# Dilated attention on TensorE: one item at a time, or two items per step

## The chip, the cores and the metric

The kernel runs on one core of a Trainium2 chip. The metric is device time in microseconds (us) of one execution; three runs of the kernel before took 3434.31, 3437.24 and 3439.19 us. All inputs and outputs are float32.

## The reference

Two sequences of 512 and 1024 tokens (1536 tokens together, width 1024) go through one encoder layer: a projection, attention and a state-space scan side by side, an output projection with a layer norm, and an expert-choice feed-forward with a second layer norm. Only the attention matters here. It has 8 heads of 64 columns and three dilated windows, merged by their log-sum-exp:

```python
DILATED_PATTERNS = ((128, 1), (512, 4), (2048, 16))
...
for window, dil in DILATED_PATTERNS:
    o_i, l_i = dilated_window_attention(q, k, v, window, dil)   # softmax over a band of keys
    outs.append(o_i); lses.append(l_i)
wts = jax.nn.softmax(jnp.stack(lses, axis=0), axis=0)
attn = jnp.sum(wts[..., None] * jnp.stack(outs, axis=0), axis=0)
```

## The kernel before

The stages follow one another: projection, attention (`stage_attend`), state-space scan, output projection, experts. The attention stage lasts from about 437 to 614 us of the span.

A head is cut into 12 *items* of 128 query tokens; there are 8 heads, so 96 items, numbered n = 12 h + j. Each item has two parts. The first is the plain window of 128 tokens (256 keys). The second works on every fourth token and holds the other two windows together; its keys are one tile of 128 for items 0 to 3 of a head (the short sequence) and two tiles for items 4 to 11. The text calls the former *narrow* and the latter *wide* items.

TensorE does three things with an item:

- `scores` (L836): four matmuls, two for each part, because the keys are split into a rounded part and a rest. They write one of four PSUM buffers `sc`. Item 0 of a head first waits for `split_done` (L840), that is, for GpSimd.
- `transposes` (L850): three (narrow) or four (wide) transposes of the probabilities into one of two PSUM buffers `tr`. They wait for the exponentials of the item (L853) and for the buffer (L854).
- `values` (L859): the products with V, one of two PSUM buffers `o`. They wait for the copy of the transposed probabilities (L864) and for the buffer `o` (L865). A float32 matmul appears as two passes, so these are six (narrow) or eight (wide) entries in the trace.

Three other engines work between these, each in an order that is written out by hand:

- VectorE (L925): for each j, the masks of item j+3 (`mask_scores`: two instructions, L905 and L908, that add the band and take the maximum), then, if j+1 is even, the copy of its transposes (L917), then `take` of item j (L923: moves the result of `values` out of `o`).
- ScalarE (L971): for each j, the copy of the transposes of j+1 if that is odd (L969), then the exponentials of item j+3 (L957 and L960).
- GpSimd (L808): the *split* of a head's q and k into rounded parts and rests, five instructions from L817 to L823 one behind the other. q and k have two buffers, so the split for head h starts only once the products with V of head h-2 are all done (L810).

SyncE loads V for a head under the same condition (L756).

TensorE's order is `body` (L874). Three items are ahead: with AHEAD = 3, step j issues the scores of item j+3, the transposes of item j+1 and the products of item j. In the last three steps of a head the scores are those of items 0, 1 and 2 of the next head, and in the last step the transposes are those of its item 0. TensorE works through its queue in this order: an instruction that waits holds all behind it.

Of the kernel before, what the change touches and what calls it, by code (L numbers as in the profile page):

```python
# [641 lines left out]
def stage_attend(nc, dram, res):  # L642
# [5 lines left out]
    ITEMS = NT  # L648
# [6 lines left out]
    AHEAD = 3  # L655
# [9 lines left out]
    def classes(j):  # L665

        g, c = j // CLS, j % CLS
        q = (c, slice(P * g, P * g + P))
        if g == 0:
            return q, (c, slice(KR, KR + P)), 1, P  # L670
        return q, (c, slice(KR + P, KR + RUN)), 2, P if g == 1 else 0

    with ExitStack() as ctx:
# [48 lines left out]
        def heads(eng, body):  # L722

            for h in range(HEADS):
                body(h, h // 2, h % 2, h == HEADS - 1)
# [5 lines left out]
        def window(k, j):  # L731

            return k[:, :, QR * j:QR * j + 2 * QR].rearrange("p c (i r) -> p i c r", i=2)
# [97 lines left out]
        @block.tensor  # L831
        def _(pe):
            pe.sem_inc(tr_mm, DEEP)
            pe.sem_inc(pv_mm, PV0)

            def scores(h, hh, s, j):  # L836
                n = ITEMS * h + j
                b = n % DEEP
                if j == 0:
                    pe.wait_ge(split_done, SPLITS * (h + 3))  # L840
                pe.wait_ge(masked, n + 1)
                out = sc[b][:, 0, :].rearrange("p (i c r) -> p i c r", i=2, c=CLS)
                pe.matmul(out, q2[s][:, P * j:P * j + P], window(k2[s], j), start=True, stop=False)
                pe.matmul(out, q2[s][:, P * j:P * j + P], window(klo[s], j), start=False, stop=True)
                (cq, qs), (ck, ks), nb, _ = classes(j)
                out = sc[b][:, 1, 0:P * nb]
                pe.matmul(out, qc[s][:, cq, qs], k2[s][:, ck, ks], start=True, stop=False)
                pe.matmul(out, qc[s][:, cq, qs], klo[s][:, ck, ks], start=False, stop=True).then_inc(score_mm, 1)

            def transposes(h, j):  # L850
                n = ITEMS * h + j
                b, d = j % 2, n % DEEP
                pe.wait_ge(exp_done, DEEP + n + 1)  # L853
                pe.wait_ge(copied[b], n // 2 + 1)  # L854
                for i in range(2 + classes(j)[2]):
                    mm = pe.transpose(tr[b][:, i, :], probs[d][:, i // 2, P * (i % 2):P * (i % 2) + P], ident[:])
                mm.then_inc(tr_mm, 1)

            def values(h, hh, s, j):  # L859
                n = ITEMS * h + j  # L860
                b = j % 2
                if j == 0:
                    pe.wait_ge(v_in[s], V_LOADS * (hh + 1))
                pe.wait_ge(copied[b], n // 2 + 2)  # L864
                pe.wait_ge(taken, n + 1)  # L865
                for i in range(2):
                    pe.matmul(o[b][:, 0:HD], pT[b][:, i, :], vn[s][:, j + i, :], start=(i == 0), stop=(i == 1))
                nb, c = classes(j)[2], j % CLS
                for i in range(nb):
                    tile = c if nb == 1 else CLS + CLS * i + c  # L870
                    mm = pe.matmul(o[b][:, HD:2 * HD], pT[b][:, 2 + i, :], vc[s][:, tile, :], start=(i == 0), stop=(i == nb - 1))
                mm.then_inc(pv_mm, 1)

            def body(h, hh, s, last):  # L874
                for j in range(ITEMS):
                    if j + AHEAD < ITEMS:
                        scores(h, hh, s, j + AHEAD)
                    elif not last:
                        scores(h + 1, hh + s, 1 - s, j + AHEAD - ITEMS)
                    if j + 1 < ITEMS:  # L880
                        transposes(h, j + 1)
                    elif not last:
                        transposes(h + 1, 0)
                    values(h, hh, s, j)

            pe.wait_ge(const_in, 48)
            pe.wait_ge(pads, 6)
            for j in range(AHEAD):
                scores(0, 0, 0, j)
            transposes(0, 0)  # L890
            heads(pe, body)

        @block.vector
        def _(dve):
# [4 lines left out]
            def mask_scores(h, j):  # L899
                n = ITEMS * h + j  # L900
                b = n % DEEP
                dve.wait_ge(score_mm, n + 1)
                dve.wait_ge(exp_done, n + 1)
                dve.sem_inc(held_dve, 1)
                dve.tensor_tensor_reduce(neg[b][:, 0, :], sc[b][:, 0, :], band[:, variant(j), :], -1.0, 3.0e38,  # L905
                                         ALU.add, ALU.min, tab[:, 0, j, h:h + 1])
                _, _, nb, at = classes(j)
                dve.tensor_tensor_reduce(neg[b][:, 1, 0:P * nb], sc[b][:, 1, 0:P * nb], comb[:, at:at + P * nb], -1.0, 3.0e38,  # L908
                                         ALU.add, ALU.min, tab[:, 1, j, h:h + 1]).then_inc(masked, 1)
# [1768 lines left out]
```

## Time and profile before

| | us |
|---|---|
| median of three runs | 3437.24 |
| the profiled execution | 3438.22 |
| its span, first to last instruction | 3436.4 |
| TensorE busy | 3334.9 (97%) |
| VectorE busy | 2291.7 (67%) |
| ScalarE busy | 1904.0 (55%) |
| GpSimd busy | 425.4 (12%) |
| granted TensorE clock, mean | 0.981 |

In the rows further down, PE is TensorE's matmuls and transposes, PEld its weight loads (they run beside PE), DVE VectorE, ACT ScalarE, POOL GpSimd. "L856" is a line of the kernel. A bracket at the end of a row of the timeline is the idle time of the engine just before, with what ended it. PEclk is the granted clock as a share of full speed, 1.00 for 2.4 GHz and 0.50 for 1.2 GHz. Starts and ends of matmuls overlap, since they are pipelined; the step from one start to the next is the rate.

### The profile page before, as it was taken

Reading aid. Unit: us, or ns where it says so; the run is one execution under the profiler, and the core shown is the slowest. Engines: PE = TensorE matmul, PEld = TensorE weight load, DVE = VectorE, ACT = ScalarE, POOL = GpSimd, SP = SyncE. Lnnn points to the kernel's source line nnn. Section 1 sums busy time; section 2 is a strip of 40 time slices with the busy share of each in tenths; the row PEclk is TensorE's granted clock in tenths of the full one; section 3 lists DMA queues with packets and bytes.
Section 4 is the critical chain, followed back from the end, with each engine's and each line's share of the span. In section 5 each row is a group of like instructions: output and inputs, shape, how many; then the busy total and the mean of one; then the engine's idle time right before and its main releaser. Section 6 shows DMA issues by size and latency. Waiting matters only on the chain.

```text
span 3436.4 us, 59208 instructions
## 1 busy us (share of the span) xinstructions
PE 3334.9 (97%) x20173; PEld 3076.5 (90%) x20173; DVE 2291.7 (67%) x3849; ACT 1904.0 (55%) x3275; POOL 425.4 (12%) x425
## 2 busy tenths in 40 slices
PE   9999989989779999999999999999999999999997
PEld 7889789878679989899998989999998989999896
DVE  6522167777676767676776767676676767677687
ACT  4222267643345656565565656566565656566576
POOL 0011066443100000000000000000000000000013
PEclk9999989999889999999999999999999999999999
DMA  4234254253367777777777777777777777777786
GB/s 181 80 111 164 79 120 118 88 210 131 132 203 237 235 232 241 244 234 239 235 239 234 237 239 232 245 234 238 235 236 231 242 242 235 238 236 228 235 290 231
DMA packets 247842, 712.47 MB, mean 207 GB/s; under 512 B 53776, under 2 KB 69072, under 8 KB 247408
## 3 DMA queue, kind: packets, MB, share of 16 engines
q1 hardware_dynamic: 230576, 650.55, 59.1%
q0 software_dynamic: 17088, 59.53, 6.0%
q8 instruction: 114, 1.87, 0.2%
q14 instruction: 64, 0.52, 0.1%
HBM read 648.01 MB, written 61.96 MB: 207 GB/s over the span
## 4 chain that ended last, share of the span: by engine, by line
PE 71%; DVE 1%; POOL 0%; issue 0%; DMA 0%; POOLq 0%; ACT 0%; DVEq 0%
PE moe_gu L2199 33%; PE moe_gu L2200 14%; PE moe_dns L2211 5%; PE moe_dns L2213 5%; PE moe_dnp L2214 5%; PE moe_dnp L2215 5%; PE moe_dns L2212 5%; PE moe_dns L2187 0%; PE moe_dns L2188 0%; DVE rtr_found L2561 0%; DVE rtr_affT L2563 0%; DVE rtr_found L2559 0%; DMA moe_xg_p<-tmp_h,moe_grow_p 0%; POOL moe_rstd L2172 0%; POOLq L1955 0%
## 5 line engine op out<-in xcount | busy, mean ns | idle before, releaser
L2199 PE MATMUL moe_gu<-moe_xgT,moe_whi 128*128 128x384 f32 x5632 | 1621.2, 362 | 1.2 <-DVE moe_xgT L2429 1.2
L2407 DVE TENSOR_TENSOR moe_wlo<-moe_raw,moe_whi 128x1024 fp32r<-128x1024 f32 x1056 | 1292.2, 1224 | 459.5 <-ACT moe_whi L2299 455.0
L2200 PE MATMUL moe_gu<-moe_xgT,moe_wlo 128*128 128x192 f32 x5632 | 1409.0, 250 | 0.0
L2299 ACT CAST moe_whi<-moe_raw 128x1024 fp32r<-128x1024 f32 x1056 | 1105.4, 1047 | 387.1 <-PE moe_dnp L2215 378.6
L2200 PEld LDWEIGHTS moe_gu<-moe_xgT,moe_wlo 128*128 128x128 f32 x5632 | 1076.8, 191 | 0.6
L2199 PEld LDWEIGHTS moe_gu<-moe_xgT,moe_whi 128*128 128x128 f32 x5632 | 1058.2, 188 | 2.2 <-DVE moe_xgT L2429 1.6
L2108 POOL DMA_INDIRECT tmp_acc<-moe_og_s,moe_srow_s x15 | 24.3, 1617 | 2069.4 <-ACT moe_og_s L2332 2069.4
L2211 PE MATMUL moe_dns<-moe_whi,moe_hid 128*128 128x512 f32 x704 | 275.9, 392 | 0.0
L2214 PE MATMUL moe_dnp<-moe_whi,moe_hid 128*128 128x512 f32 x704 | 275.6, 392 | 0.0
L2213 PE MATMUL moe_dns<-moe_wlo,moe_hid 128*128 128x512 f32 x704 | 275.6, 391 | 0.0
L2215 PE MATMUL moe_dnp<-moe_wlo,moe_hid 128*128 128x512 f32 x704 | 275.5, 391 | 0.0
L2212 PE MATMUL moe_dns<-moe_whi,moe_hid 128*128 128x512 f32 x704 | 275.4, 391 | 0.0
L2312 ACT CAST moe_hid<-moe_prod 128x192 f32 (+1 forms) x352 | 124.3, 353 | 147.5 <-DVE moe_prod L2416 146.6
L2306 ACT COPY moe_part<-moe_gu 128x384 f32<-128x384 f32 x176 | 84.3, 479 | 205.2 <-PE moe_gu L2200 205.0
L2306 ACT COPY rtr_found<-moe_gu 128x384 f32<-128x384 f32 x176 | 84.4, 480 | 203.6 <-PE moe_gu L2200 203.4
L2413 DVE TENSOR_TENSOR moe_guv<-moe_gu,moe_part 128x384 f32<-128x384 f32 x176 | 98.1, 558 | 129.4 <-ACT moe_part L2306 129.4
L2413 DVE TENSOR_TENSOR moe_guv<-moe_gu,rtr_found 128x384 f32<-128x384 f32 x176 | 98.2, 558 | 113.7 <-ACT rtr_found L2306 113.7
L263 PE MATMUL prj_ps<-prj_whi,prj_xhi 128*128 128x512 f32 (+1 forms) x480 | 170.0, 354 | 0.0
L264 PE MATMUL prj_ps<-prj_wlo,prj_xhi 128*128 128x512 f32 (+1 forms) x480 | 168.5, 351 | 0.0
L265 PE MATMUL prj_ps<-prj_whi,prj_xlo 128*128 128x512 f32 (+1 forms) x480 | 167.9, 350 | 0.0
L2215 PEld LDWEIGHTS moe_dnp<-moe_wlo,moe_hid 128*128 128x128 f32 x704 | 132.2, 188 | 29.0
L2213 PEld LDWEIGHTS moe_dns<-moe_wlo,moe_hid 128*128 128x128 f32 x704 | 132.2, 188 | 29.0
(346 smaller groups left out, 4296.9 us busy)
## 6 DMA issues: line engine op xcount, KB each, us to landing
moe_raw<-in_w_ffn SPq DMA_DIRECT2D x1056, 512.0 KB, 3.4
res_early<-in_w_in SPq DMA_DIRECT2D x10, 1024.0 KB
tmp_qkT<-prj_share POOLq DMA_DIRECT2D x24, 256.0 KB, 2.6
res_early<-tmp_qkT SPq DMA_DIRECT2D x16, 384.0 KB, 6.6
res_early<-tmp_xbc SPq DMA_DIRECT2D x12, 512.0 KB, 3.8
res_early<-in_x SPq DMA_DIRECT2D x12, 512.0 KB, 5.6
tmp_h<-res_early SPq DMA_DIRECT2D x12, 512.0 KB, 2.6
tmp_acc<-res_early SPq DMA_DIRECT2D x12, 512.0 KB, 4.0
```

The lines of the kernel that those rows point to most:

```text
L263: pe.matmul(out, hi, mhi, start=(k == 0), stop=False)
L2199: pe.matmul(out[:, a, 0:2 * CAP], whi[c][:, j, :], x, start=(j == 0), stop=False)
L2200: mm = pe.matmul(out[:, a, 0:CAP], wlo[c][:, j, :], x[:, 0:CAP], start=False, stop=(j == KD - 1))
L2211: pe.matmul(dns[:, n, :], hid[:, k, S_HI], hi[:, cols], start=first, stop=False)
L2212: pe.matmul(dns[:, n, :], hid[:, k, S_LO], hi[:, cols], start=False, stop=False)
L2213: pe.matmul(dns[:, n, :], hid[:, k, S_HI], lo[:, cols], start=False, stop=last)
L2214: pe.matmul(dnp[:, n, :], hid[:, k, P_BOTH], hi[:, cols], start=first, stop=False)
L2215: mm = pe.matmul(dnp[:, n, :], hid[:, k, P_BOTH], lo[:, cols], start=False, stop=last)
L2299: act.copy(whi[c][:], raw[c][:]).then_inc(hi_done, 1)
L2306: act.copy(part[s][:], gu[s][:, :, CAP:2 * CAP]).then_inc(part_out, 1)
L2407: dve.tensor_tensor(wlo[c][:], raw[c][:], whi[c][:].bitcast(F32), ALU.subtract).then_inc(lo_done, 1)
L2413: dve.tensor_tensor(guv[s][:], gu[s][:, :, 0:CAP], part[s][:], ALU.add).then_inc(summed, 1)
```

## The change

Only TensorE's order changes. A step now takes a pair of items j and j+1 (j even): the scores of j+3 and j+4, the transposes of j+1 and j+2, the products of j and j+1. All instructions, buffers and waits are the same ones as before, and the orders of the other engines are as they were.

```diff
             def body(h, hh, s, last):
-                for j in range(ITEMS):
-                    if j + AHEAD < ITEMS:
-                        scores(h, hh, s, j + AHEAD)
-                    elif not last:
-                        scores(h + 1, hh + s, 1 - s, j + AHEAD - ITEMS)
-                    if j + 1 < ITEMS:
-                        transposes(h, j + 1)
-                    elif not last:
-                        transposes(h + 1, 0)
+                for j in range(0, ITEMS, 2):
+                    for i in (j + AHEAD, j + AHEAD + 1):
+                        if i < ITEMS:
+                            scores(h, hh, s, i)
+                        elif not last:
+                            scores(h + 1, hh + s, 1 - s, i - ITEMS)
+                    for i in (j + 1, j + 2):
+                        if i < ITEMS:
+                            transposes(h, i)
+                        elif not last:
+                            transposes(h + 1, 0)
                     values(h, hh, s, j)
+                    values(h, hh, s, j + 1)
```

Written out with s, t and v for scores, transposes and products, and a dash for items of the next head, the end of a head was s11 t9 v8, s0' t10 v9, s1' t11 v10, s2' t0' v11. It becomes s11 s0' t9 t10 v8 v9, s1' s2' t11 t0' v10 v11.

## Rows read from the trace of the kernel before

**Rows 1.** Windows, head 2 and head 7: stretch, length, busy by engine, PEclk, DMA.
```profile
490.87:511.80 20.93, 20.42 (x181) 20.27 (x181) 15.05 (x67) 15.53 (x55) 15.13 (x5) 1.00 0.50 114
595.56:614.04 18.48, 18.48 (x166) 18.35 (x164) 12.99 (x54) 13.47 (x46) 0.00 (x0) 1.00 0.39 144
```

**Rows 2.** Waits in the attention stage: who for whom, us, times, longest.
```profile
PE att_sc L843 <- POOL att_qc L823: 3.3, 6, 0.6
...
PE att_o L867 <- DMA att_vc<-tmp_v: 5.1, 1, 5.1
```

**Rows 3.** Timeline of POOL: start, length, line, tiles.
```profile
445.27 2.89 POOL L818 CAST att_k<-att_raw 128x1536 fp32r<-128x1536 f32 x1
...
470.15 1.47 POOL L817 CAST att_q<-res_early 128x1536 fp32r<-128x1536 f32 x1 [11.15 <-PE att_o L871]
471.56 3.03 POOL L818 CAST att_k<-res_early 128x1536 fp32r<-128x1536 f32 x1
...
491.06 1.47 POOL L817 CAST att_q<-att_raw 128x1536 fp32r<-128x1536 f32 x1 [5.64 <-PE att_o L871]
```

**Rows 4.** Timeline of PE, end of head 1.
```profile
485.48 0.39 PE L843 MATMUL att_sc<-att_k,att_q 128*128 128x256 f32 x1 [0.55 <-POOL att_qc L823]
...
490.26 0.61 PE L871 MATMUL att_o<-att_vc,att_pT 128*128 128x64 f32 x4
```

**Rows 5.** Timeline of all engines, one wide step in head 2.
```profile
500.27 0.19 PEld L843 LDWEIGHTS att_sc<-att_k,att_q 128*128 128x128 f32 x1
500.30 0.36 PE L843 MATMUL att_sc<-att_k,att_q 128*128 128x256 f32 x1
...
500.50 0.28 PE L844 MATMUL att_sc<-att_klo,att_q 128*128 128x256 f32 x1
...
500.75 0.46 PEld L856 LDWEIGHTS att_tr<-res_ident,att_probs 128*128 128x128 f32 x4
500.85 0.60 PE L856 MATMUL att_tr<-res_ident,att_probs 128*128 128x128 f32 x4
...
501.18 0.53 PEld L867 LDWEIGHTS att_o<-att_vn,att_pT 128*128 128x128 f32 x4
...
501.68 0.61 PE L871 MATMUL att_o<-att_vc,att_pT 128*128 128x64 f32 x4
...
502.07 0.19 PEld L843 LDWEIGHTS att_sc<-att_k,att_q 128*128 128x128 f32 x1
...
502.54 0.28 PE L848 MATMUL att_sc<-att_klo,att_qc 128*128 128x256 f32 x1
```

**Rows 6.** Timeline: VectorE's takes and masks, ScalarE's exponentials.
```profile
497.43 0.28 DVE L923 COPY res_att<-att_o 128x128 f32<-128x128 f32 x1
497.63 0.42 DVE L905 CUSTOM_DVE_ANT_0 att_neg<-att_sc,att_band 128x256 f32<-128x256 f32 x1
...
502.33 0.29 DVE L923 COPY res_att<-att_o 128x128 f32<-128x128 f32 x1 [0.32 <-PE att_o L871]
...
503.04 0.42 DVE L905 CUSTOM_DVE_ANT_0 att_neg<-att_sc,att_band 128x256 f32<-128x256 f32 x1 [0.42 <-PE att_sc L848]
...
503.86 0.51 ACT L957 ACTIVATE att_probs<-att_neg,res_tab 128x256 f32<-128x256 f32 x1 [0.71 <-DVE res_tab L908]
...
504.76 0.18 ACT L960 ACTIVATION_READ_ACCUMULATOR att_probs<-att_neg,res_tab 128x1 f32 x1
...
507.30 0.42 DVE L905 CUSTOM_DVE_ANT_0 att_neg<-att_sc,att_band 128x256 f32<-128x256 f32 x1 [1.07 <-PE att_sc L848]
...
507.98 0.51 ACT L957 ACTIVATE att_probs<-att_neg,res_tab 128x256 f32<-128x256 f32 x1 [1.23 <-DVE res_tab L908]
```

**Rows 7.** Windows at either clock, columns as in rows 1.
```profile
437.00:446.00 9.00, 5.10 (x22) 4.51 (x22) 3.13 (x17) 4.11 (x17) 2.14 (x2) 0.50 1.18 203
650.00:655.00 5.00, 3.19 (x18) 2.19 (x17) 4.90 (x9) 3.44 (x8) 4.14 (x4) 1.00 0.36 105
655.07:658.49 3.42, 3.42 (x16) 3.32 (x16) 2.76 (x4) 0.38 (x2) 1.94 (x2) 0.50 0.00 0
```

## The prediction

> **What bounds the kernel now.** The page comes first, for its busy times: TensorE is busy for nearly the whole span, so a change of its order can only matter where TensorE waits, or where an order costs less per instruction. The change touches the attention stage alone, some 177 us, so I went on to windows that each run from the end of one head's last product to the end of the next head's [rows 1]. A full head takes 20.93 us, the last one 18.48 us with TensorE never idle; heads 1 to 6 all have the first length, from 20.91 to 20.96.
>
> Two views say what sets the 20.93. The waits of the stage show TensorE at L843 held six times by GpSimd's L823 [rows 2]: item 0 of a next head comes before its split is done. The timeline of POOL shows the circle [rows 3, 4]: head 0's last product ends at 469.96, the split starts 0.19 later at 470.15, and s0' of head 2 starts at 485.48, as soon as the split ends, 15.33 after its start. From there TensorE needs 5.39 to the end of head 1's last product (490.26 + 0.61 = 490.87), and the next split starts at 491.06. So 0.19 + 15.33 + 5.39 = 20.91: a circle through GpSimd sets the head, with some 0.55 us of TensorE idle in each. What counts is therefore not TensorE's total work but *the work that stands in its queue between s0' and the head's last product*.
>
> TensorE's own rates come from the weight loads of one wide step [rows 5]: scores 500.27 to 500.75, 0.48; four transposes to 501.18, 0.43; eight product passes to 502.07, 0.89; 1.80 together. Narrow items: three transposes 0.33, six passes 0.67, and scores about 0.45 (an estimate: two of the four matmuls have half the columns).
>
> **The change, part by part.** *Fewer turns between kinds of work.* Nothing is removed, so only the turns can save. All sixteen weight loads of a step come 0.11 to 0.12 apart on average whatever precedes them (0.48/4, 0.43/4, 0.89/8) [rows 5]. The only mark of a turn is that the first scores matmul takes 0.36 where the next takes 0.28. If that 0.08 were all lost time, 48 turns fewer would give 48 x 0.08 = 3.8 us; if it is only the start of a pipeline, 0. I take 0, nearest to the even loads, and keep the 3.8 for a rival.
>
> *s0' moves forward past t9 and v8.* Before, s0' stood behind v8. Now s11 and s0' stand together, and t9, t10, v8, v9 come after. The split's start and length stay what they were (it is released by the last product of the head before the last). So the circle grows by exactly what now stands behind s0' and didn't: t9 and v8, 0.43 + 0.89 = 1.32 us. New head: 0.19 + 15.33 + 6.71 = 22.23. This holds for six heads: 6 x 1.32 = 7.9 us. It holds as long as TensorE still comes to s0' before the split ends, and as nothing in the 6.71 waits; both are worked out next.
>
> *A new circle through VectorE.* VectorE's order is unchanged: the mask of j+4 stands behind `take` of j, which waits for v(j). Before, v(j) was issued ahead of s(j+4). Now s(j+4) is early, but its mask still waits for v(j), and t(j+4) is already wanted in the next pair. From the end of v(j) to the end of v(j+2):
> - `take` starts 0.04 after the product's end (502.29 to 502.33) [rows 5, 6];
> - the mask starts after it. Where its inputs were long there it started 0.20 after the take's start (497.43, 497.63); where it had to be released by TensorE it came 0.22 after the release (a product's end at 502.82 by the bracket), so 0.50 from the take's start at worst. I take 0.20, the row with this very situation;
> - mask to exponential 0.82 (503.04 to 503.86), narrow 0.68 (507.30 to 507.98); the exponential 1.08 (to 504.94), narrow about 0.1 less; a hand-over to TensorE, 0.05 as the 0.04 above;
> - four transposes and eight passes 1.44 (500.85 to 502.29) [rows 5].
>
> Sum 3.63 for wide items. TensorE's own pace for a pair is 1.80 x 2 = 3.60. So a wide pair stalls by little, but pairs with narrow items, whose products and transposes are shorter, stall more. Walking a head from its start: v0 ends 2.26 after the last product (s3, s4, t1, t2, v0; no stall). v0 to v2: pace 0.67 + 0.96 + 0.76 + 0.67 = 3.06, circle 3.63 - 0.22 = 3.41. v2 to v4: pace 3.38, circle 3.63. v4 to v6: 3.63. Then v7 and s11, 1.37. TensorE comes to s0' after 2.26 + 3.41 + 3.63 + 3.63 + 1.37 = 14.30; the split is there after 15.52. So in six heads these stalls hide under the wait for GpSimd, which is still some 1.2 us long; at the worst price (0.30 more in each circle, four times) 15.5, just hidden.
>
> Behind s0': t10 needs the exponential of item 10, long done after that wait. t0' needs `take` of 8: circle from v8 to v10 with narrow mask, exponential and three transposes about 0.04 + 0.20 + 0.68 + 0.98 + 0.05 + 1.33 = 3.28 against a pace of 0.89 + 0.90 + 0.43 + 0.33 + 0.89 = 3.44. No stall; at the worst price 0.14, six times 0.8.
>
> *Last head*, where no split is wanted: to v6 12.93, v6 to v8 by the circle 3.63 (pace 3.12), then v9, t11, v10, v11 3.10: 19.66 against 18.48, +1.2. At worst +2.7.
>
> *Opening.* TensorE waits 5.1 us for V before the first product [rows 2], at half clock [rows 7]. s4 and t2 now run in that wait, (0.48 + 0.33) x 2 = 1.6 earlier. Head 0 pays circles back: while the clock is low the pace is the slower, later v2 to v4 0.25, v4 to v6 0.03, v6 to v8 0.5. Net -0.8; between -1.6 and +0.1.
>
> Sum: 7.9 + 1.2 - 0.8 = 8.3 us on the profiled execution, 3438.22 to 3446.5. The median shown lies 0.98 below that execution, so about **3445.6 us**. Bounds: circles that cost nothing 7.9 - 1.6 = 6.3 (3443.5); all at the worst price 7.9 + 0.8 + 2.7 + 0.1 = 11.5 (3448.7).
>
> SyncE's loads of V are released by the same last product and had a head's length to land; a longer head only gives them more. The stage behind starts when attention ends, so the delay passes on whole.
>
> **The clock.** TensorE's idle time at s0' doubles, from 0.55 to 1.2 us. The trace shows what such idling can do: in 650 to 655 it was busy 3.19 of 5 us at full clock, and the next 3.4 us were granted half [rows 7]. After the change the 5 us around s0' would be busy about 3.8. A half-clock stretch of 3.42 us costs half of it, 1.7 us, and behind s0' that lies on the path. The Trainium skill ("TensorE: Matmul & The Clock Gate", section "A second HAM failure mode: psum-queue depth-cycling") warns of this, of small idle times between groups of matmuls that make the clock swing; by that rule each of the six heads would lose such a stretch and the stage would end about 10 us later still. The trace before doesn't bear it out for idle times of 0.55: the head shown with it kept 1.00 [rows 1].
>
> **Rivals.**
> 1. *Faster: the turns are real and the split isn't late.* Place: s0'. It decides whether the split is done when TensorE gets there; if it were, the 7.9 falls away, the opening gives 1.6, and turns up to 3.8: 3438.22 - 5.4 = 3432.8, by the median 3431.9. For it: the longer first matmul. Against it: TensorE already waits there in all six heads, and comes there no later than before. Chance 0.05.
> 2. *No change: GpSimd is quicker when VectorE works less.* L818 took 2.89 where VectorE was mostly idle, 3.03 beside a busy one [rows 3], 5%. Were the whole split 5% shorter, 0.75 x 6 = 4.5 comes off, and 3441.1 is left. Against it: VectorE's work per head is the same, spread over 6% more time. Chance 0.12.
> 3. *The clock falls* in each head: 3445.6 + 10.2 = 3455.8. In one or two heads, 3447 to 3449. Chance of the full case 0.07.
>
> **How the numbers follow.** The forecast holds 0.76, with a range of its own of 3443.5 to 3448.7. A measurement tells 0.2%, 6.9 us, from no change: slower means over 3444.1. Of the forecast's range the part below that is about a sixth, 0.11 of its 0.76. Slower 0.65 + 0.07 = 0.72 and some of rival 2's upper end, 0.74; same 0.21; faster 0.05. The range must leave out no more than 2 in 10: rival 1 and the full clock case are left out, 0.12, and it reaches over rival 2 and over three half-clock stretches: 3440 to 3451.
>
> **What would show it.** Right: windows of heads 1 to 6 at 22.2 to 22.4 instead of 20.93; the wait of L843 for L823 about 1.2 long instead of 0.55; 6.7 from s0' to the last product; new waits of L856 for L960 in the last head, with the mask right behind the take; the last head at 19.7. Wrong: heads that stay near 20.9, a split that is done before s0', weight loads closer than 0.11, or a granted clock below 1.00 in heads 1 to 6.

## The result, and the profile after

The changed kernel took 3444.5 us in the median of 20 runs (3440.71 to 3451.15), the kernel before 3434.76 (20 runs, 3432.43 to 3439.19): a ratio of 1.0027, 95% interval 1.0021 to 1.0033, or some 9 us slower. The profiled execution took 3441.83, its span 3440.0.

The windows between ends of heads answer to [rows 1]: head 2, head 6 and head 7 of the changed kernel (stretch, length, busy time of PE, PEld, DVE, ACT, POOL, granted clock, DMA share, GB/s).

```profile
492.38:514.62 22.24, 21.01 (x182) 20.23 (x181) 14.14 (x67) 15.16 (x54) 15.07 (x5) 1.00 0.48 108
581.32:603.55 22.23, 21.00 (x181) 20.23 (x181) 14.13 (x67) 15.26 (x54) 15.07 (x5) 1.00 0.42 111
603.55:623.47 19.92, 19.30 (x166) 18.36 (x164) 12.47 (x54) 13.29 (x46) 0.00 (x0) 1.00 0.35 132
```

A full head went from 20.93 to 22.23 us, the last from 18.48 to 19.92. Look at the weight loads: 20.27 us busy in the full head before, 20.23 after. TensorE does the same work; it waits more. The waits from 450 to 625 us, behind the opening, say for whom. In the kernel before TensorE waited there in the attention stage for GpSimd alone [rows 2]; now it waits longer for GpSimd, and for ScalarE's exponentials too:

```profile
PEld att_sc L843 <- POOL att_qc L823: 6.8, 6, 1.2
PEld att_tr L856 <- ACT att_probs L963: 6.6, 17, 0.6
PE att_sc L843 <- POOL att_qc L823: 5.5, 6, 1.0
PE att_tr L856 <- ACT att_probs L963: 2.0, 9, 0.3
```

The circle of [rows 3, 4] is there with the same members. From the timelines of POOL and PE of the changed kernel, head 2:

```profile
492.58 1.47 POOL L817 CAST att_q<-att_raw 128x1536 fp32r<-128x1536 f32 x1 [7.00 <-PE att_o L871]
...
504.81 3.00 POOL L823 CAST att_qc<-att_q 128x1536 fp32r<-128x1536 f32 x1
514.81 1.47 POOL L817 CAST att_q<-res_early 128x1536 fp32r<-128x1536 f32 x1 [7.00 <-PE att_o L871]
```
```profile
507.87 0.39 PE L843 MATMUL att_sc<-att_k,att_q 128*128 128x256 f32 x1 [0.81 <-POOL att_qc L823]
...
514.01 0.61 PE L871 MATMUL att_o<-att_vc,att_pT 128*128 128x64 f32 x4
```

The split starts at 492.58 and s0' at 507.87, 15.29 later (15.33 before); from s0' to the end of the last product (514.62) it is 6.75 (5.39 before), and 0.19 on the next split starts. The 1.36 more is what moved behind s0': t9 and v8, summed at 1.32. TensorE has no wait in that stretch.

The second circle shows too. In these rows of VectorE, ScalarE and TensorE, `take` (now L926, since the changed kernel has three more lines above it) follows the product at 501.33 + 0.61, the mask (L908) 0.21 after the take's start, the exponential (L960) 0.80 later:

```profile
501.33 0.61 PE L871 MATMUL att_o<-att_vc,att_pT 128*128 128x64 f32 x4
...
501.98 0.29 DVE L926 COPY res_att<-att_o 128x128 f32<-128x128 f32 x1 [1.23 <-PE att_o L871]
...
502.19 0.41 DVE L908 CUSTOM_DVE_ANT_0 att_neg<-att_sc,att_band 128x256 f32<-128x256 f32 x1
...
502.99 0.51 ACT L960 ACTIVATE att_probs<-att_neg,res_tab 128x256 f32<-128x256 f32 x1 [1.11 <-DVE res_tab L911]
...
503.90 0.19 ACT L963 ACTIVATION_READ_ACCUMULATOR att_probs<-att_neg,res_tab 128x1 f32 x1
...
505.02 0.61 PE L871 MATMUL att_o<-att_vc,att_pT 128*128 128x64 f32 x4
```

From the end of one product to the end of the next but one it is 3.69 us (501.94 to 505.63).

Attention ended 9.43 us later (623.47 against 614.04): 7.83 from the six heads, 1.44 from the last, 0.16 from the opening. What lies behind attention took 2816.5 us in this execution and 2822.4 in the one before; in all executions profiled here it lies between 2816.5 and 2822.7, whichever kernel ran. So the spans differ by only 3.6 us and the medians by 9.7.

### The profile page after: what moved, and what is told of

The parts are those of the page before. It is cut to its first block, busy times and chain, and to the rows that moved or that the text cites. A ratio compares the mean times of both kernels' runs of the same rounds, so it can differ in the third digit from the quotient of the medians.

```text
span 3440.0 us, 59208 instructions
## 1 busy us (share of the span) xinstructions
PE 3333.9 (97%) x20173; PEld 3071.1 (89%) x20173; DVE 2284.0 (66%) x3849; ACT 1901.1 (55%) x3275; POOL 425.8 (12%) x425
## 4 chain that ended last, share of the span: by engine, by line
PE 71%; DVE 1%; POOL 0%; issue 0%; DMA 0%; POOLq 0%; ACT 0%; DVEq 0%
PE moe_gu L2202 32%; PE moe_gu L2203 14%; PE moe_dns L2214 5%; PE moe_dns L2216 5%; PE moe_dnp L2217 5%; PE moe_dnp L2218 5%; PE moe_dns L2215 5%; PE moe_dns L2190 0%; PE moe_dns L2191 0%; DVE rtr_found L2564 0%; DVE rtr_affT L2566 0%; DVE rtr_found L2562 0%; DMA moe_xg_p<-tmp_h,moe_grow_p 0%; POOL moe_rstd L2175 0%; DVE moe_xgT L2432 0%
```

## The experiments

Each was timed against the kernel before; the two last are one execution each. "Head" is the length of the windows above, from the end of one head's last product to the end of the next head's.

**VectorE in pairs too.** If the second circle made the time, this should give it back. In short form:

```diff
-for j in range(ITEMS): mask_scores(j+3); copy_even(j+1); take(j)
+for j in range(0, ITEMS, 2): mask_scores(j+3); mask_scores(j+4); take(j); copy_even(j+2); take(j+1)
```

> The changed kernel with VectorE's order put in pairs too (masks of j+3 and j+4, take of j, copy of j+2, take of j+1), so that no mask stands behind the take of an item of its own pair. Theory: the six full heads are set by the circle through GpSimd's split, so they stay at 22.2 us and only the last head goes from 19.9 back to 18.5 and the opening gains up to 1.6; in all 6 to 8 us slower than the kernel before. Rival (the circle take, mask, exponential, transposes is what made the time): heads fall to 20.9 or less, and the time is that of the kernel before or below.

3453.16 us, ratio 1.0055 (1.0041 to 1.0069): slower than either theory said. The last head is back at 18.55, as the theory said. But full heads take 23.9, where it said 22.2. Three windows of this kernel: head 2, a stretch in it, the last head:

```profile
494.83:518.73 23.90, 22.11 (x181) 21.90 (x181) 14.99 (x66) 14.71 (x55) 15.10 (x5) 0.93 0.43 100
510.76:514.17 3.41, 3.41 (x19) 3.41 (x18) 0.64 (x4) 2.13 (x8) 0.00 (x0) 0.50 0.33 75
614.16:632.71 18.55, 18.55 (x166) 18.41 (x164) 12.69 (x53) 12.47 (x44) 0.00 (x0) 1.00 0.39 143
```

and its wait for GpSimd:

```profile
PEld att_sc L843 <- POOL att_qc L823: 11.7, 6, 2.0
PE att_sc L843 <- POOL att_qc L823: 10.5, 6, 1.8
```

Without the second circle TensorE reaches s0' sooner and waits there longer, 1.7 to 1.8 us; the split still takes 15.2 us. Behind each of the six waits the granted clock was 0.50 for 3.4 us, and s0' to the last product took 8.39 instead of 6.75. So the circle through GpSimd fixes the head (the rival's 20.9 is out), and the second circle had been spreading TensorE's idle time: with it, 0.9 us at s0' left the clock at 1.00 in all six heads of the profile above. Whether it is the length of the idle time that matters is asked further down.

**The split released earlier.** q, k and their rests are last read by the scores of the head before the last, not by its products, so the split can start some 7 us sooner.

```diff
-pool.wait_ge(pv_mm, ITEMS * h + ITEMS)
+if hh:
+    pool.wait_ge(score_mm, ITEMS * (h - 1))
```

> The changed kernel, but a head's split waits for the scores of the head before the last instead of for its products with V, so it is done long before item 0 of the next head. Theory: the wait for GpSimd is gone and the circle through VectorE comes out: 2.26 + 3.47 + 3 x 3.69 + 3.44 + 0.89 = 21.1 us for heads 1 to 6, last head 19.9; 2 to 4 us slower than the kernel before. Rival (the split is not what sets the heads): heads stay at 22.2, 9 us slower.

3436.9 us, ratio 1.0004 (0.9996 to 1.0013). Five of the six heads take 21.14 or 21.15, one 21.28. Head 3 and the last head:

```profile
512.87:534.01 21.14, 20.86 (x181) 20.15 (x181) 14.12 (x67) 15.26 (x54) 13.76 (x6) 1.00 0.51 114
597.45:617.36 19.91, 19.30 (x165) 18.35 (x164) 12.47 (x54) 13.30 (x46) 0.00 (x0) 1.00 0.36 133
```

21.14 where the sum of the second circle gave 21.1, and no wait for GpSimd is left in it. Attention ended 3.3 us later than before; the medians differ by 0.6, under the 2 to 4 expected and within what the interval allows.

**Both edits.**

> The changed kernel with both edits: VectorE in pairs and the early split. Theory: neither circle is left, TensorE is never idle in a head: 20.2 us for heads 1 to 6, last head 18.5; 4 to 6 us faster than the kernel before, and the same as one item per step with the early split, within 1 us. Rival (fewer turns between kinds of work save time): heads at 19.7, up to 3.8 us below one item per step with the early split.

3432.99 us, ratio 0.9992 (0.9983 to 1.0001), which is not clear of no change; 4 to 6 us faster had been expected. Two neighbouring heads differ:

```profile
468.10:488.32 20.22, 20.22 (x181) 20.22 (x181) 14.90 (x66) 14.70 (x55) 9.63 (x4) 1.00 0.53 119
488.32:509.66 21.34, 20.49 (x182) 20.29 (x181) 14.99 (x66) 14.71 (x55) 17.41 (x7) 1.00 0.49 112
```

The expected 20.2 came in every other head only. In the others the split was late again, held by the load of q and k, which stands behind the 15 loads of V in SyncE's queue:

```profile
487.57 1.47 POOL L818 CAST att_q<-att_raw 128x1536 fp32r<-128x1536 f32 x1 [10.51 <-DMA att_raw<-tmp_qkT]
```

**One item per step, split released earlier.** The same edit of the split in the kernel before.

> The kernel before (one item per step) with the early split alone. Theory: the 0.55 to 0.75 us of waiting for GpSimd per head go: 20.2 us for heads 1 to 6, 4 to 5 us faster than before. Rival (TensorE's pace, not the split, set the 20.93): no change.

3432.35 us, ratio 0.9984 (0.9975 to 0.9992), heads of 20.16 to 20.22 and no wait of TensorE. Head 3 and the last head:

```profile
511.36:531.51 20.15, 20.15 (x181) 20.15 (x181) 15.13 (x67) 15.62 (x55) 13.65 (x5) 1.00 0.54 119
592.00:610.48 18.48, 18.48 (x165) 18.34 (x164) 12.99 (x54) 13.46 (x46) 0.00 (x0) 1.00 0.37 139
```

The wait that the kernel before had was worth some 0.75 us a head.

**s0' back behind v8**, the rest in pairs. In short form:

```diff
-scores(11); scores(0'); transposes(9); transposes(10); values(8); values(9)
+scores(11); transposes(9); transposes(10); values(8); scores(0'); values(9)
```

> The changed kernel, but the scores of item 0 of the next head go back behind v8 (s11, t9, t10, v8, s0', v9); all else in pairs. Theory: only s0', v9, s1', s2', t11, t0', v10, v11 (about 4.9 us) stand behind the split, so the circle through GpSimd would need only 20.3 and no longer sets the head; the circle through VectorE does: 2.26 + 3.47 + 3 x 3.69 + 3.89 + 0.89 = 21.6 us for heads 1 to 6 instead of 22.2, no wait for GpSimd, some 4 us faster than the changed kernel, 5 us slower than before. Rival (the place of s0' doesn't matter, pairs cost by themselves): 22.2, as the changed kernel.

3440.87 us, ratio 1.0017 (1.0008 to 1.0026). Head 4, and the only waits of TensorE left in the stage:

```profile
534.86:556.46 21.60, 20.98 (x181) 20.17 (x181) 14.13 (x67) 15.17 (x54) 15.11 (x5) 1.00 0.49 111
```
```profile
PEld att_tr L856 <- ACT att_probs L965: 10.6, 24, 0.6
...
PE att_tr L856 <- ACT att_probs L965: 4.3, 16, 0.3
```

21.60 as summed (one of the six heads took 21.73), no wait for GpSimd. The place of s0' alone moves the head from 22.23 to 21.60, where the second circle takes over.

**VectorE in pairs, s0' behind t9 and t10.**

> The kernel with VectorE in pairs as well, in which the clock fell once in each of six heads behind 1.7 us of idling at s0'; here s0' goes behind t9 and t10, so TensorE comes to it 0.87 later and less stands behind it. Theory (the length of the idling decides): about 0.9 us idle, the clock stays at 1.00, heads of 0.19 + 15.23 + 0.05 + 5.9 = 21.4 us instead of 23.85; about 15 us faster than that kernel and 1 to 3 slower than before. Rival (the clock falls because VectorE's masks come early, or by the place of s0'): it falls again and heads take 23.0.

3440.89 us, ratio 1.0014 (1.0005 to 1.0023). Heads 1 and 2:

```profile
469.31:492.35 23.04, 22.11 (x181) 21.87 (x181) 15.08 (x66) 15.20 (x56) 15.14 (x5) 0.93 0.46 104
492.35:513.77 21.42, 20.51 (x182) 20.28 (x181) 14.98 (x66) 14.57 (x53) 15.10 (x5) 1.00 0.49 112
```

Four heads take 21.42, as the circle through GpSimd gives with less behind s0'; heads 1 and 3 take 23.05 with a fall of the clock. All six idle for 0.90 to 0.94 us at s0'. So neither theory holds whole: the length of the idling does not decide by itself. The median is 6.4 us above the kernel before, where the theory said 1 to 3.

**All in pairs, early split, early load.** The load of q and k goes ahead of the loads of V:

```diff
-if h > 1: load_raw(h, s)
+if 0 < h < HEADS - 1: load_raw(h + 1, 1 - s)
```

> Pairs on TensorE and VectorE, the early split, and SyncE's load of a head's q and k moved one place ahead of the loads of V, which had made every second split late (heads of 21.3 beside 20.23). Theory: all full heads at 20.2, the last at 18.5, the same pace as one item per step with the early split (20.16); the products start earlier in head 0, so 1 to 3 us faster than that one and 5 to 8 us faster than before. Rival (fewer turns save): heads at 19.7, 8 to 11 us faster than before.

3427.8 us, ratio 0.9980 (0.9971 to 0.9989): the fastest of all. Head 2 and the last head:

```profile
489.67:509.89 20.22, 20.22 (x181) 20.22 (x181) 14.90 (x66) 14.70 (x55) 15.12 (x6) 1.00 0.53 118
590.80:609.37 18.57, 18.57 (x165) 18.43 (x164) 12.68 (x53) 12.46 (x44) 0.00 (x0) 1.00 0.39 143
```

With TensorE never idle, a head in pairs takes 20.22 and one by one 20.16, the last head 18.57 and 18.48. Fewer turns save nothing. Against one item per step with the early split the ratio's intervals overlap; the 1.1 us between their ends of attention (609.37 and 610.48) comes from head 0 (469.44 and 470.98), not from the rate.

**One item per step, the split made longer** by a copy into a spare tile.

```diff
+pool.tensor_copy(spare[:], raw[s][:, 0, :])
 pool.tensor_copy(q2[s][:], raw[s][:, 0, :]).then_inc(split_done, 1)
```

> The kernel before, one item per step, with an extra copy of 1.4 us at the start of each split (into a spare tile that nobody reads). It doubles the disputed wait without any pairs. Theory: the circle through GpSimd passes it on whole, 20.93 + 1.4 = 22.3 us a head, and since TensorE now idles for about 1.9 us at s0' the clock falls once per head, 1.6 more: 24.0; in all 17 to 20 us slower than before. Rival 1 (the clock fell only through the order in pairs): 22.3 a head, 8 to 9 us slower. Rival 2 (the split is not on the path): no change.

3456.51 us, ratio 1.0057 (1.0043 to 1.0071). Heads 1 and 2:

```profile
470.50:495.82 25.32, 23.42 (x181) 23.29 (x181) 15.21 (x67) 16.32 (x58) 16.46 (x6) 0.87 0.42 95
495.82:518.14 22.32, 22.14 (x182) 21.99 (x182) 15.01 (x66) 14.74 (x51) 16.51 (x6) 0.92 0.46 107
```

Three heads take 22.3, so 1.4 us in the split is 1.4 us in the head, with no pairs at all; head 5, with its clock at 1.00 throughout, shows it clean (22.33). The other three take 25.2 to 26.7, with stretches at 0.50 of 10 us and more; head 2 still has the rest of one (its clock is 0.92), which GpSimd's split covers. TensorE idled for 1.9 us at s0' in four of the six heads, and three of these idle times were followed by a fall; in the other two heads the low clock had slowed it so far that it came when the split was done. So the clock falls without pairs too, and rival 1 is out. The last fall reached into the last head, which took 20.50. My 24.0 for every head was wrong; the interval of the ratio, 15 to 24 us slower, still holds the 17 to 20 named.

**The changed kernel, two more executions.**

> The changed kernel once more, to see whether its runs differ by the clock in the heads. In the first profile none of six idle times of 0.9 us at s0' was followed by a fall; in the kernel with VectorE in pairs and s0' behind t10 two of six of the same length were. Theory (the spread of the 20 runs, 3440.7 to 3451.2, is partly such falls): in this or the next look at least one head of the six takes 23.8 instead of 22.2. Rival (the spread lies wholly in the stages behind attention): all six at 22.2 in both looks, last product 9 to 10 us later than before.

> As the look before: theory, a head of 23.8 behind a fall of the clock in one of the two; rival, all at 22.2 and the difference between runs behind the attention stage.

The first took 3443.07 us, all six heads 22.21 to 22.26. The second took 3451.32. Heads 3 and 4, and the stretch in head 4:

```profile
514.34:536.56 22.22, 21.00 (x182) 20.22 (x181) 14.12 (x67) 15.26 (x54) 15.06 (x5) 1.00 0.49 108
536.56:560.41 23.85, 22.63 (x181) 21.86 (x181) 14.05 (x67) 15.26 (x54) 15.07 (x5) 0.93 0.45 100
552.17:555.58 3.41, 3.41 (x18) 3.41 (x18) 0.01 (x1) 1.57 (x5) 0.00 (x0) 0.50 0.27 58
```

Heads 4 to 6 each took 1.6 us more behind a fall. Attention ended at 628.07 instead of 623.47. So the theory came true in this execution, and the spread does not lie wholly behind attention; of the 9.5 us between its span and that of the first profile, 4.6 lie in attention and 4.9 behind it. How many of the 20 runs had such falls is not shown, since only three executions of the changed kernel were profiled.

## Why the prediction was right

The time forecast was 3445.6, measured 3444.5, from a baseline that in 20 runs lay 2.5 us lower than in the first three; the change was +9.7 in the medians, the sum +8.3. That the time came within 1.1 us is in part luck: the baseline was taken 2.5 too high and the change 1.4 too low, and the two errors partly cancel. The better test is the attention stage of the profiled execution, part by part: 9.43 against 8.3.

- *s0' moves forward past t9 and v8*: 1.32 a head, six times 7.9; measured 7.83. The early split (21.14), s0' behind v8 (21.60) and the longer split (22.3, one by one) each move the head as the circles say.
- *The second circle*: 3.63, measured 3.69. TensorE's wait at s0' was forecast 1.2 long; its rows have 0.81 to 0.97 between matmuls, and on average 1.1 between weight loads. The last head was forecast +1.2 and came out +1.44: four circles of 0.06 more.
- *Opening*: -0.8, measured +0.16, the largest miss. V landed later in this execution: the first product starts at 448.02, before at 447.39. The sum had no term for that. From the first product on, head 0 took 22.10 instead of 22.57, and 21.72 and 22.16 in the two later executions; so the gain came in part, and with single executions no closer than that.
- *Turns*: taken at 0; the two kernels without idle time confirm it (20.22 and 20.16). Rival 1 fails twice over: nothing to save, and the split was late.
- *Rival 2*, a quicker GpSimd: the split took 15.23 instead of 15.29. Its 5% was 0.4%.
- *The clock*, rival 3: 0.07 for a fall in each head, with one or two heads priced beside it and up to three within the range. It happens in some executions and some heads: none of six in two profiles, three of six in the third. The rule cited from the Trainium skill ("TensorE: Matmul & The Clock Gate", section "A second HAM failure mode: psum-queue depth-cycling"), that small idle times between groups of matmuls make the clock swing, is borne out in that third execution, 1.6 us a head, and not in the other two.

What I had not seen is what it is worth that the two waits are tied. The second circle cost nothing in full heads, as said; it also kept the idle time at s0' short, 0.9 us instead of 1.7. Taking it away alone brought a fall of the clock in each of six heads and lengthened them by 1.6 us each (23.86 against 22.23), while the last became 1.4 shorter; attention ended at 632.71 instead of 623.47.

## What to carry to other kernels

When a reordering keeps the work, look for circles: an engine that is released by the end of something and releases the start of something else. The price of moving an instruction ahead of others is then what now stands behind it in the circle, here 1.3 us a head, even where the engine has idle time to spare. And look for a wait that asks for more than it needs (all products, where the scores would do): it can be what gives the order its price. With that wait relaxed, and VectorE's order and the load of q and k moved to suit, a full head takes 20.22 us in pairs and 20.16 one by one.

## What was not expected of the hardware

Idle times of 0.9 us of TensorE were followed by 3.4 us at half clock in some heads and not in others, in the same kernel and the same order: 0 of 6, 0 of 6 and 3 of 6 in three executions of the changed kernel, 2 of 6 with s0' behind t10, 0 of 3 with both edits (0.74 to 0.96 us). With 1.7 us it was 6 of 6, with 1.9 us one item per step 3 of 4, with the 0.5 to 0.6 us of the kernel before 0 of 6. The idle time's length alone does not say it; what else does was not settled.
